# Eight changes to the order of loads, gates, scores and closes in a decoder layer on eight cores

### Which function is being tuned?

```python
mod = silu(c) @ w_ada + b_ada          # 6 pieces: shift1, scale1, gate1, shift2, scale2, gate2
# mixer
h = LN0(x) * (1 + scale1) + shift1
q, k, v, zu, zv = split(h @ w_in)      # q, k get a partial rotary
A = softmax_with_sink(mask(q @ k.T)) @ v               # window 128, 8 heads, 2 key heads
B = gelu(zu) * (tril(W_s) @ LN(gelu(zv)) + b_s)        # chunks of 128 rows
x = LN1(alpha * x + gate1 * (concat(A, B) @ w_o))
# FFN, 2816 hidden columns
h = LN0(x) * (1 + scale2) + shift2
x = LN2(alpha * x + gate2 * ((silu(h @ w_gate) * (h @ w_up)) @ w_down))
```

### What was edited?

- The rows `vecs[0:3]` and `b_gate[0]` were loaded spread over 128 partitions by four DMAs. Now two small DMAs bring the four rows to four partitions, TensorE spreads each with two f32 products, and ACT copies the result. `x` for tile 3 is loaded after the second piece of `w_in`.
- `w_o` is loaded ahead of chunks 4 and 5 of `w_ada` (gate1), `wsT[1]` later; chunks 7 to 11 are loaded one step later. Chunks 4 and 5 are worked on at the start of step 3 instead of within step 2, chunk 9 in step 10 instead of 6.
- The scores' four key products stand in a row, then their four mask products.
- `project_out` signals each half of 512 columns, and `close_mixer` works on halves.
- In the FFN the close of a group's last tile is in four parts, between the first `gated` calls of the next group; the first two `xa` loads of a group stand ahead of the store. The last tile's `down` and close go by halves, and it is stored in two halves.
- `w_down` is loaded in two parts, its first 14 of 22 pieces at step `NPOS`; a piece of `w_up` is loaded in the step after that.

```diff
@@ -80,7 +80,9 @@
-ADA_IN = {2: (4, 5), 3: (6,), 4: (7,), 5: (8,), 6: (9,), 12: (10,), 13: (11,)}
+ADA_IN = {4: (6,), 5: (7,), 6: (8,), 10: (9,), 12: (10,), 13: (11,)}
+
+GATE_IN = 3
 KEYS_IN = {7: 0, 8: 1}
...
@@ -235,7 +237,7 @@
         wd_sb = W2[:].rearrange("p (f n) -> p f n", f=NF)
-        WD = [(0, 5), (5, 14), (14, NF)]
+        WD = [(0, 14), (14, NF)]
...
@@ -433,6 +445,8 @@
             e.dma_start(out=expsink[:], in_=sinks[0:1, :].broadcast_to([128, 8])).then_inc(d_snk, 16)
+            e.dma_start(out=vrow[0:3, :], in_=vecs[0:3, :]).then_inc(d_row, 16)
+            e.dma_start(out=vrow[3:4, :], in_=b_gate[0:1, :]).then_inc(d_row, 16)
             load_x(1)
             for n in range(2):
                 e.dma_start(out=bsf[n * 32:n * 32 + 8, :, :], in_=bsr.rearrange("g h t -> h g t")).then_inc(d_bsr, 16)
@@ -440,11 +454,8 @@
             e.wait_ge(d_win[0], 16)
             load_x(2)
-            e.dma_start(out=sgu_gb, in_=vecs[0:1, :].broadcast_to([128, D])).then_inc(d_sgu, 16)
+            e.wait_ge(d_win[1], 16)
             load_x(3)
-            e.dma_start(out=gate1[:], in_=b_gate[0:1, :].broadcast_to([128, D])).then_inc(d_bg1, 16)
-            for i in range(2):
-                e.dma_start(out=lnv[:, i, :], in_=vecs[1 + i:2 + i, :].broadcast_to([128, D])).then_inc(d_ln, 16)
             for p in range(1, NPOS + 2):
...
@@ -477,22 +488,28 @@
             for g, qs in enumerate(GROUPS):
+                nxt = GROUPS[g + 1] if g + 1 < NG else []
+
+                for q in nxt[0:2]:
+                    if q != 3:
+                        load_xa(q)
                 if g:
                     store_y(qs[0] - 1)
                     load_res(qs[1])
-                nxt = GROUPS[g + 1] if g + 1 < NG else []
-                for q in nxt:
-                    if q != 3:
-                        load_xa(q)
+                for q in nxt[2:]:
+                    load_xa(q)
                 for q in qs[:-1]:
...
-            store_y(NQ - 1)
+            for half in range(2):
+                c = slice(half * 512, (half + 1) * 512)
+                e.wait_ge(s_y, NQ + half)
+                e.dma_start(out=y_dst(NQ - 1)[:, c], in_=res[(NQ - 1) % 2][:, c]).then_inc(d_y[(NQ - 1) % 2], 16)
...
@@ -588,15 +605,15 @@
             e.dma_start(out=wsT_sb, in_=wsT[0]).then_inc(d_wsT, 16)
-            e.dma_start(out=wsTs_sb, in_=wsT[1]).then_inc(d_wsT, 16)
             e.dma_start(out=trl, in_=trilT.rearrange("g p t -> p g t")).then_inc(d_trl, 16)
             e.dma_start(out=ind, in_=hind).then_inc(d_ind, 16)
+            e.dma_start(out=w_o_sb, in_=w_o.rearrange("(k p) n -> p k n", p=128)).then_inc(d_wo, 16)
             terms_x(1)
             load_ada(4)
             load_ada(5)
-            e.dma_start(out=w_o_sb, in_=w_o.rearrange("(k p) n -> p k n", p=128)).then_inc(d_wo, 16)
             terms_x(2)
             load_ada(6)
+            e.dma_start(out=wsTs_sb, in_=wsT[1]).then_inc(d_wsTs, 16)
             e.dma_start(out=ckb, in_=ck.rearrange("b j c -> j b c")).then_inc(d_ck, 16)
             e.wait_ge(s_cm, 1)
             for h in range(2):
@@ -604,11 +621,11 @@
                             in_=cv[:, :, h * 64:(h + 1) * 64].rearrange("b j d -> j b d")).then_inc(d_cv, 16)
             for p in range(1, NPOS + 2):
                 a = p - 2
-                if p == 3:
+                if p == 4:
                     load_ada(7)
                     load_ada(8)
-                if p in (4, 5, 6):
-                    load_ada(p + 5)
+                if p in (5, 6, 7):
+                    load_ada(p + 4)
                 if p == 12:
...
@@ -625,6 +642,10 @@
                     load_down(*WD[0], d_wd[0])
+                if p == NPOS + 1:
+
+                    e.wait_ge(s_txr, NQ)
+                    load_piece(wub, w_up, 1, d_wub)
                 if mixed(a):
                     terms_close(a)
                     x1_gain(a)
@@ -641,12 +662,10 @@
             e.wait_ge(d_x1[0], x1_stored(15)[1])
             e.wait_ge(d_x1[1], x1_stored(16)[1])
-            load_piece(wub, w_up, 1, d_wub)
             load_piece(wgb, w_gate, 2, d_wgb)
             load_piece(wub, w_up, 2, d_wub)
-            e.wait_ge(s_wo, NQ)
-            for n in (1, 2):
-                load_down(*WD[n], d_wd[n])
+            e.wait_ge(s_wo, 2 * NQ)
+            load_down(*WD[1], d_wd[1])
             def close(q):
...
@@ -668,14 +687,15 @@
                 e.wait_ge(d_ring[c % NSLOT], 16 * (c // NSLOT + 1))
-                for grp, b in ((1, 7), (0, 5)):
-                    if grp == 1:
-                        e.wait_ge(s_ada, ADA_NO[c - 1] - c % 2)
-                    else:
-                        e.wait_ge(s_ada, ADA_NO[c - 1])
-                        e.wait_ge(s_gl, p)
+                e.wait_ge(s_sTe, 1)
+                for n, grp in enumerate((1, 0)):
+                    if c // 2 == 5:
+                        e.wait_ge(s_ada, ADA_NO[c - 1] - (c % 2 if n == 0 else 0))
+                        if n:
+                            e.wait_ge(s_gl, p)
                     for k in range(8):
-                        ins = e.matmul(out=bank(b), lhsT=siluTe[:, grp, k, :], rhs=wa[:, k, :], start=(k == 0), stop=(k == 7))
+                        ins = e.matmul(out=bank(gate_banks(c)[n]), lhsT=siluTe[:, grp, k, :], rhs=wa[:, k, :],
+                                       start=(k == 0), stop=(k == 7))
                     ins.then_inc(s_adamm, 1)
...
@@ -762,20 +781,27 @@
                 t = tile_of(p)
...
+
                 for kvh in range(2):
                     r = slice(kvh * 64, (kvh + 1) * 64)
...
+                    for n in range(2):
+                        e.matmul(out=bank(1 + 2 * kvh + n), lhsT=qkT[r, (t - 1 + n) % 2, 512:640], rhs=qkT[r, t % 2, 0:512],
+                                 start=True, stop=False)
+                for kvh in range(2):
+                    mask(bank(1 + 2 * kvh), 0 if t == 1 else 1)
+                    mask(bank(2 + 2 * kvh), 2).then_inc(s_sc, 1)
             def values(p):
...
@@ -848,7 +876,7 @@
                                        start=(k == 0), stop=(k == 7))
-                ins.then_inc(s_wo, 1)
+                    ins.then_inc(s_wo, 1)
             def transpose_h2(q):
...
@@ -898,6 +926,14 @@
                     e.wait_ge(s_fz, q - 1)
+                if q == NQ - 1:
+
+                    for half in range(2):
+                        for f in range(NF):
+                            ins = e.matmul(out=bank(b + half), lhsT=hidT[:, f, t * 128:(t + 1) * 128],
+                                           rhs=wd_sb[:, f, half * 512:(half + 1) * 512], start=(f == 0), stop=(f == NF - 1))
+                        ins.then_inc(s_dn, 1)
+                    return
                 for f in range(NF):
...
@@ -914,6 +950,19 @@
             ins.then_inc(s_siluTp, 1)
+            def spread(v):
+
+                if v == 0:
+                    e.wait_ge(s_vsel, 1)
+                    e.wait_ge(d_row, 32)
+                    e.wait_ge(s_ada, ADA_NO[3])
+                else:
+                    e.wait_ge(s_vec, v)
+                for half in range(2):
+                    ins = e.matmul(out=bank(2 + half), lhsT=vsel[:, v, :], rhs=vrow[:, half * 512:(half + 1) * 512],
+                                   start=True, stop=True)
+                ins.then_inc(s_vm, 1)
+
             e.wait_ge(s_sT, 1)
...
@@ -922,6 +971,8 @@
             transpose_x(1)
+            spread(0)
+            spread(1)
             project_qkv(0)
             transpose_qk(0)
@@ -929,8 +980,18 @@
                 early, late = p < NPOS, p > 1
                 if early:
                     project_qkv(p)
+                if p == 1:
+                    spread(2)
+                    spread(3)
+                    e.wait_ge(s_vec, 4)
                 if p - 1 in PREP:
                     transpose_h2(PREP[p - 1])
+                if p == GATE_IN:
+
+                    e.wait_ge(s_ex, 2 * (p - 1))
+                    ada_gate(4, p)
+                    ada_gate(5, p)
+                    e.wait_ge(s_ada, ADA_NO[5])
                 if p - 1 == SMP:
...
@@ -1123,9 +1181,15 @@
             e.activation(out=cos_sb[:], in_=ang, func=AF.Sin).then_inc(s_trig, 1)
+            def copy_vector(v):
+                e.wait_ge(s_vm, v + 1)
+                e.copy(out=(sgu_gb, lnv[:, 0, :], lnv[:, 1, :], gate1[:])[v], in_=bank(2, 2)).then_inc(s_vec, 1)
+
             norm_x(0)
             norm_x(1)
             evac_x(0)
+            copy_vector(0)
+            copy_vector(1)
             copy_qkv(0)
             evac_x(1)
             copy_qk_t(0)
@@ -1134,6 +1198,9 @@
                 early, late = p < NPOS, p > 1
                 if early:
                     copy_qkv(p)
+                if p == 1:
+                    copy_vector(2)
+                    copy_vector(3)
                 if p - 1 in PREP:
...
@@ -1349,21 +1418,29 @@
             def close_mixer(p):
-                m = p
-                f_ = bank(6, 2)
```

(158 more changed lines are left out.)

16 lines of the change are left out of this document (8 added, 8 removed).

### What did one profiled run look like?

The page is one execution under the profiler, slowest core; times in us unless marked ns, Lnnn a source line. Parts: engine busy times, 40 slices in busy tenths (PEclk is TensorE's granted clock), DMA queues, the critical chain, the costliest instruction groups (busy, mean ns, idle before and its releaser), DMA issues.

```text
span 937.4 us, 15236 instructions; the slowest of 8 cores (926.7 to 937.4 us)
## 1 busy us (share of the span) xinstructions
PE 798.6 (85%) x5145; PEld 437.9 (47%) x5145; DVE 421.0 (45%) x861; ACT 337.2 (36%) x588; POOL 242.1 (26%) x349
## 2 busy tenths in 40 slices
PE   0228889988899978799698999899989998999895
PEld 0113344544444434456344654465446544654772
DVE  4214365656665655334145335433453254316415
ACT  2125467787777777424101420142013201310110
POOL 2322257566576655441000000000000000000000
PEclk9998899999999989799989999999999999999998
DMA  9999997931249981449913001300130013001101
GB/s 155 154 209 183 150 169 142 167 103 49 84 106 182 209 154 53 101 125 191 165 47 135 23 1 45 135 24 2 45 134 24 1 45 134 2 1 68 69 1 45
DMA packets 49549, 89.90 MB, mean 96 GB/s; under 512 B 10033, under 2 KB 30225, under 8 KB 49442
## 3 DMA queue, kind: packets, MB, share of 16 engines
q0 software_dynamic: 34144, 37.49, 29.1%
q1 hardware_dynamic: 15330, 51.45, 16.7%
HBM read 108.07 MB, written 20.32 MB: 137 GB/s over the span
## 4 chain that ended last, share of the span: by engine, by line
PE 54%; DMA 16%; DVE 12%; issue 6%; POOL 4%; ACT 3%; SPq 2%; another core or an unknown queue 1%; DVEq 0%; POOLq 0%; ACTq 0%
PE ps L907 17%; PE ps L888 11%; PE ps L892 11%; DMA W<-w_in 5%; DMA W<-w_down 5%; PE ps L849 4%; PE ps L704 3%; DVE st L1191 2%; DMA RX<-xp 2%; PE ps L678 2%; DVE ps L1358 1%; DVE RX L1362 1%; PE ps L753 1%; PE ps L754 1%
## 5 line engine op out<-in xcount | busy, mean ns | idle before, releaser
L1176 ACT ACTIVATE sg<-ps 128x384 f32<-128x384 f32 (+1 forms) x132 | 61.6, 470 | 346.4 <-PE ps L888 346.3
L907 PE MATMUL ps<-W,RH 128*128 128x512 bf16 x748 | 164.4, 382 | 11.1 <-DMA W<-w_down 11.1
L1375 DVE TENSOR_TENSOR RH<-sg,ps 128x384 bf16<-128x384 f32 (+1 forms) x132 | 69.5, 531 | 176.8 <-PE ps L892 141.4
L704 PE MATMUL ps<-W,RH 128*128 128x512 bf16 (+1 forms) x552 | 122.1, 373 | 20.7 <-DMA W<-w_in 12.8
L907 PEld LDWEIGHTS ps<-W,RH 128*128 128x128 bf16 x748 | 73.4, 98 | 100.4 <-issue 14.3
L888 PE MATMUL ps<-RH,WA 128*128 128x384 bf16 (+1 forms) x528 | 95.7, 326 | 18.5 <-DVE RH L1375 18.5
L892 PE MATMUL ps<-RH,WA 128*128 128x384 bf16 (+1 forms) x528 | 96.0, 327 | 0.0
L888 PE MATMUL ps<-RH,RX 128*128 128x384 bf16 (+1 forms) x528 | 91.9, 317 | 0.0
L892 PE MATMUL ps<-RH,RX 128*128 128x384 bf16 (+1 forms) x528 | 91.9, 317 | 0.0
L704 PEld LDWEIGHTS ps<-W,RH 128*128 128x128 bf16 x552 | 53.7, 102 | 74.3 <-issue 33.7
L520 POOL TENSOR_SCALAR rsP<-mvP 128x1 f32<-128x1 f32 x17 | 3.8, 221 | 320.3 <-DVE mvP L1193 320.3
(11 more groups left out here) (155 smaller groups left out, 970.0 us busy)
## 6 DMA issues: line engine op xcount, KB each, us to landing
RX<-w_ada POOLq DMA_DIRECT2D x12, 1024.0 KB, 27.8
RR<-x1d SPq DMA_DIRECT2D x24, 512.0 KB, 3.6
x1d<-RX SPq DMA_DIRECT2D x17, 512.0 KB, 4.2
yp<-RR SPq DMA_DIRECT2D x16, 512.0 KB, 2.7
RX<-xp SPq DMA_DIRECT2D x12, 512.0 KB, 8.2
xa<-x1d SPq DMA_DIRECT2D x10, 512.0 KB, 5.4
WA<-w_gate POOLq DMA_DIRECT2D x1, 2816.0 KB, 26.5
WA<-w_up POOLq DMA_DIRECT2D x1, 2816.0 KB, 33.9
```

What stands on the lines that cost most here:

```text
L704: ins = e.matmul(out=out[:, 0:w], lhsT=hT[:, k, :], rhs=w_in_sb[:, k, c0:c0 + w], start=(k == 0), stop=(k == 7))
L907: ins = e.matmul(out=bank(b + half), lhsT=hidT[:, f, t * 128:(t + 1) * 128], rhs=wd_sb[:, f, half * 512:(half + 1) * 512], start=(f == 0), ...
L1176: e.activation(out=sg[:, (f % 2) * 384:(f % 2) * 384 + N], in_=bank(2 * (f % 2))[:, 0:N], func=AF.Silu).then_inc(s_si, 1)
L1375: e.tensor_tensor(out=hidT[:, f, 0:N], in0=sg[:, (f % 2) * 384:(f % 2) * 384 + N], in1=bank(2 * (f % 2) + 1)[:, 0:N], op=ALU.mult).then_in ...
```

### How long did it take before?

| what | before |
|---|---|
| median of three runs | 934.84 us |
| profiled execution, its own time | 938.91 us |
| its span on the slowest core (core 1) | 937.4 us |
| spans of all cores | 926.7 to 937.4 us |
| mean granted TensorE clock of the cores | 0.961 to 0.977 |
| busy: PE (matmul) / DVE / ACT / POOL | 798.6 / 421.0 / 337.2 / 242.1 us |
| DMA, mean over the span | 90 MB written by the core's queues, 96 GB/s |

### What was predicted before the run?

The prediction took TensorE to bound the kernel, with gains where it stands idle: 12 + 6 + 14 + 10 + 3 = 45 us, less 4 for overlap, 41 us, so 894 us, with a range of 880 to 910.

### Faster or slower?

New time over old: 0.9542, so faster.

The changed kernel takes 893.15 us (891.03 to 893.32, four runs) beside 935.28 us of the kernel before: ratio 0.9542, interval 0.9517 to 0.9568, or 42 us less. The predicted time was 894 us.

The account below looks back on a forecast made before the run.

Parts of the forecast that it names:

- The turns: FFN group turns: statistics and norm hold up the product that frees the PSUM banks; spreading them gains 14 of 18.5 us.
- The mixer: Mixer steps: a close by halves begins under the second half's products; 6 us of 10.8 us of rotary waits gained.
- keys in a row: Mixer scores: putting the key products in a row was counted as nothing.
- The start: First mixer steps, behind weight and x loads: first close some 8 us sooner, a later x load shorter; 12 us in all.
- strongest way to the other side: Mixer: step 3's gate products and serial spreading delay every step by over 40 us, ending at 940 us; chance of slower 0.02.
- w_down: FFN: the 11.1 us of waits for w_down should go, its 14 pieces loading while the queue is half idle; 10 us.
- The end: Last tile, closed by VectorE alone: by halves, 5 of 8.1 us remain; 3 us gained.
- 4 us off for overlap: Whole kernel: 4 us taken off the 45 us sum for gains that overlap or turn into other waits.

### Why the time came out as predicted, and where the steps did not

The main cause of the 42 us (935.28 to 893.15 us) is at the turns of the FFN's groups, 23.9 us of 45.2 us by TensorE's timeline, and the larger part of that, 15.5 us, is an order of issue on SyncE: the load of `x` for the next group stood behind the store of the tile being closed. With that order alone changed, the kernel before went to 0.9823 of its time (925.27 us beside 942.15 us), 17 us less.

**The turns, 14 us predicted, 23.9 us measured.** The prediction said that nearly all of the 18.5 us of waits for the hidden tile come because the statistics and the norm hold up the product. This step failed, in cause and in size. The norm does hold it, but that is the smaller part: the spreading of the close carries 8.4 us of the 23.9 us. The waits list names the hidden product as the releaser in both gaps of a turn, but in the longer one that product was itself behind VectorE's wait of 5.08 us for the load of `x`; the chain of waits shows it, from the norm over the store (2.65 us) and the load (5.72 us) to the statistics. Spreading the close alone made the kernel slower, 946.93 us beside 942.15 us (1.0047); taking the spreading out of the changed kernel cost 9 us, not 14. The size was too low because the price of a gap is more than its wait: behind 2.94 us of idle time sixteen matmuls of 384 columns held TensorE for 4.2 us instead of 2.6, the first eight of them at a granted clock of 0.50.

**The mixer, 6 us predicted for the close by halves and nothing for the keys in a row.** This was the wrong way round. With the close on whole rows again the changed kernel took 894.02 us, no difference. The key products in a row alone, on the kernel before, brought the mean span to between 921.6 and 924.3 us, where the kernel before beside it had 931.1 and 932.5 us, since the scores of a tile take 1.4 us of TensorE instead of 2.5. The prediction took 10.8 us of TensorE's waits for the rotary (the first step of the attention's queries and keys on VectorE) for the room to gain in. These did not shrink: from 80 us on their median over the cores is 10.0 us before, 12.5 us after, and 11.6 us after with the close on whole rows. The total in the list fell from 20.1 to 13.7 us by the one wait at the start, 9.3 us, now 1.6 us. What shortened the steps that no load and no gate chunk holds, from 16.6 to 15.7 us, was TensorE's own work in them: with the key products alone they took 15.6 us.

**The start, 12 us predicted, 6 us measured.** With the front as before (rows spread by DMA, gate chunks ahead of `w_o`) the changed kernel takes 6 us more, 900.82 us. The first output projection did start 15.5 us earlier, but step 3 holds TensorE for both gate chunks and their addition, and took 26.0 us where it took 18.4. The prediction named this as its strongest way to the other side; it is real, and took 7.6 us of the lead. The prediction counted the wait of 9.3 us for the first rotary into this stall. It was a different one: on VectorE the statistics of tile 2, which waited 14.75 us for that tile's load, stood ahead of that rotary, and stand behind it after the change; but the wait lay beside the load of `w_in`, which ended 11 us after it. TensorE's spreading, put down as hidden, is in part on the chain that ended last, from 66.57 to 71.43 us.

**w_down, 10 us predicted; 12.5 us gained in `down` and 3.4 us lost ahead of it.** The mechanism was right: no wait for `w_down` is left. What it left out is that the early load runs beside the load of `x` for the first turn, which took 13.17 us, and VectorE waited 5.0 us for it, 1.2 us with `w_down` and the piece of `w_up` late again. With both late again the mean span grew by 9.3 us, and the time by 6 us.

**The end, 3 us predicted, 2.4 us measured.** From TensorE's end to the end 11.3 us became 8.9 us. The close by halves begins late, because VectorE still works on the tile before when the first half is ready: on the slowest core it takes that half up 3.2 us after its last product, and the second half 0.64 us after TensorE's end. This was not tried alone.

That the time was hit to 1 us is luck, since errors cancelled: the turns gave 9.9 us more than stated, while the front and the mixer together gave 9.9 us (by the start of the last output projection) where 18 were stated, and `w_down` and the end about 2 us less. The prediction's 4 us off for overlap also came out by luck: in the profiled executions the gains of the stages add up (45.2 us, against 46.0 us on the slowest core), and the medians differ by only 42 us because the profiled execution of the kernel before took 938.91 us, 3.6 us over its median.

### What carries over to other kernels?

When a wait's releaser is an engine with a fixed program, look at what that engine itself waited for just before: the row in the list names the last link, the timeline the cause. In a queue that issues in program order, loads that depend on nothing new belong ahead of a store that waits for a result; delaying such a store by spreading the work ahead of it can otherwise cost more than it frees. Price a gap on TensorE by the length of the whole stretch around it, not by the wait.

### What did the runs show of the hardware?

- Products that contract over 64 rows, two on each half of the partitions, overlap if they stand in a row: four of 512 columns in 0.54 us, where four over all 128 rows in a row take 0.22 us apiece. The Trainium skill, "TensorE: Matmul & The Clock Gate", section "Part 3: Packing small matmuls — row/col tiling", says that matmuls on different row groups overlap; the trace agrees. In alternation with products over all rows no overlap is seen: each of the eight starts 0.32 us behind the one ahead, the products over all rows too, so the alternation costs more than the overlap. Why is not shown here.
- GpSimd's first step on the statistics (a tensor_scalar of 128x1) took 221 ns in the kernel before and with the close in one piece, but 863 ns on average in the changed kernel and 925 ns with the close spread alone, kernels where VectorE's centring, with two inputs in SBUF, follows the statistics at once. The Trainium skill, "SBUF — State Buffer", section "Who interferes with whom", says that a VectorE instruction with two SBUF inputs blocks a GpSimd instruction that reads SBUF. The trace agrees: at 877.59 us on core 4 of the changed kernel the step takes 1.31 us beside a centring of 1.29 us that began at 877.53. It is on the chain that ended last only this once, ahead of the last tile's close. These are POOL's groups of the kernel before and after (columns as in the page's part 5):

```profile
L520 POOL TENSOR_SCALAR rsP<-mvP 128x1 f32<-128x1 f32 x17 | 3.8, 221 | 320.3 <-DVE mvP L1193 320.3
```

```profile
L537 POOL TENSOR_SCALAR rsP<-mvP 128x1 f32<-128x1 f32 x17 | 14.7, 863 | 291.7 <-DVE mvP L1260 285.3
```
